# Even mixing phase of a hybrid recurrent trunk, chunks of 64: another order of work on four engines, and block diagonals taken with masks of full height

## The chip, the core and the metric

One core of one Trainium2 chip runs the whole kernel. Times are device microseconds of one execution; a kernel's time is the median of several runs. The engines are PE (TensorE, matrix products and transposes), DVE (VectorE), ACT (ScalarE), POOL (GpSimd) and SP (SyncE, which here only issues transfers). Each engine runs its own instruction list in order and waits on semaphores for the others.

## The reference, cut to what matters

Two layers. The even layer runs retention heads and RWKV-7 heads side by side from one input projection; the odd layer is a gated delta network. The change touches the mixing part of the even layer, for 2048 prompt rows and 8 samples of 8 rows:

```python
def even_layer(h, pos, s_ret, s_rwkv, s_shift, ...):
    p = jnp.einsum('bld,de->ble', rmsnorm(h, norm_w), w_in)     # not in this phase
    ...
    o, s_ret_new = retention_chunked(q, k, v, s_ret)            # 4 heads, q and k rotated
    o_ret = (head_rmsnorm(o) * ret_w) * silu(rg)
    ...
    w = -softplus(-(w0 + tanh(wd) @ w2)) - 0.5                  # low rank
    log_decay = -exp(w);  a = sigmoid(a0 + ad @ a2)
    kk = l2norm(kr * k_k);  kr = kr * (1.0 + (a - 1.0) * k_a)
    # per row and head:  S = S * exp(lw) - (S @ kk) (kk * a)^T + v k^T ;  y = S @ r
    y, s_rwkv_new = rwkv7_recurrence(r, log_decay, kr, vr, kk, a, s_rwkv)
    y = head_groupnorm(y) * ln_w + ln_b + sum(r * kr * r_k) * vr
    out = concatenate([o_ret, y * silu(gb)], -1) @ w_out
    return h + out, ...
```

The recurrence is computed in chunks of 64 rows. Within a chunk the rows depend on each other through a unit lower triangular matrix of 64x64 per head, which is inverted by doubling: blocks of 2, 4, 8, 16 and 32.

## The kernel before

`build` runs four phases in turn: `project_phase` (even), `mix_even_phase`, `project_phase` (odd), `mix_odd_phase`. Only `mix_even_phase` (L594) is changed. It goes over 17 tiles of 128 rows (two chunks of 64 each; the last tile, PT = 16, holds the samples). A loop of steps (L799) is written out once for each engine, and in one step five tiles are in work at different stages: p = t - 1 is projected with the output weights and added to the residual, t goes through the recurrence, n = t + 1 has its triangles inverted and its retention done, m = t + 2 has keys and decays made, q = t + 3 is loaded and goes through the low-rank product. So steady steps have all five, t = 0 has no p, and from t = 14 on there is no q.

The order within a step is the order of the calls in each engine's loop:

- PE (L1905): `values_part` and `from_state` (t), `solve`, `state_of_chunk`, `outputs_of_solved` for the two chunks of t; `level_X(n, b)` and `level_T(n, b)`, the two products of a doubling level b; `key_side`, `turn_q_k`, `ret_scores`, `ret_out`, `ret_delta` (n); `turn_factors`, `sums`, `turn_sums`, `key_scores` (m); `low_rank` (q); `turn_mix` (t), the transposes of the mixed rows. `project(p, part)` is one of eight projection pieces of six 128x512 products each; `beside(count, parts...)` places pieces, or filler products where there is no p yet. Pieces 2, 3, 6 and 7 take half of their weights from a ring of two buffers that SP reloads.
- ACT (L1199): `low_rank_input` (tanh of 64 channels of q, which waits for q's channel load), `log_decays`, `key_factors`, `exponentials` (m), `right_side` (copies the right side of t's system, for which `solve` waits), `level` (copies a level's result), and others.
- DVE (L1485): `mask(n, b)` and `turn_blocks(n, b)` between the products of a level, `decays`, `keys`, `factors`, `lengths`, `low_products` (m; its last part cuts the block diagonals out of `IL` into `ILc`), `solved` and `new_state` (t), `attention` (n), `mixed` and `split_mix` (t, write and split the mixed rows), `residual` (p), `diagonals` (n, copies the inverted blocks into `TF`).
- POOL (L1043): gates, bonus, rotation of queries and keys, the retention half of the mixed rows.
- SP (L859): in each step `load_xs(q)` (the channels of q: first the last block of 128 channels, 64 KB, that `low_rank_input` needs, then the rest), `load_tok(m)`, four ring loads, `load_g(n)` (behind mixed), `store_h(p)` (behind the second residual), `load_x(t)` (behind the end of that store, as there is one buffer). SP's order is not changed.

Of the kernel before, what the change touches and what calls it, by code (L numbers as in the profile page):

```python
# [12 lines left out]
P = 128  # L13
# [4 lines left out]
PT = SEQ // P  # L18
# [539 lines left out]
def even_block_tables():  # L558


    t = np.arange(Q)
    low = [((t[:, None] // seg == t[None, :] // seg) & (t[:, None] < t[None, :])).astype(np.float32) for seg in (P, DEC_T)]
    return np.concatenate([block_tables()] + [np.tile(m, (P // Q, 1)) for m in low], 1)
# [30 lines left out]
def mix_even_phase(nc, t_in, out):  # L594
# [6 lines left out]
    with ctx:  # L601
# [19 lines left out]
        blocks = sb("blocks", [P, 8, Q])  # L621
# [88 lines left out]
        def piece(ap, j):  # L710
# [21 lines left out]
            "lin_ready lora0_ready lora1_ready tanh_ready lw_ready decays_ready exps_ready kk_raw squares_ready k_ready bonus_in "  # L732
# [10 lines left out]
        s_ptc = sem("T_written")  # L743
        s_pass = sem("waits_passed")
# [24 lines left out]
        def level_count(n, b):  # L769


            return LV[n] + levels_of(n).index(b) + 1 if b in levels_of(n) else None

# [151 lines left out]
        def _(pool):  # L925
# [18 lines left out]
            def gate_bonus(t):  # L944
# [5 lines left out]
                if t < PT:  # L950
                    await_chunk(pool, "state_new", t, 0)
# [23 lines left out]
            def scale_queries(n):  # L975
                await_(pool, "qkT_written", n)
                await_(pool, "ret_ready", n - 1)
                if n < PT:
                    await_(pool, "factors_ready", n + 1)
# [56 lines left out]
            nc.gpsimd.memset(TF[:], 0.0)  # L1036
# [6 lines left out]
            for p, t, n, m, q in STEPS:  # L1043
                if t == 0:
                    pool.wait_ge(s_rows, 1)
                if t is not None:
                    weigh_gates(t)
                if m is not None:
                    state_decays(m)
                    bonus(m)  # L1050
                if t is not None:
                    gate_bonus(t)
                if n is not None:
                    scale_queries(n)
                if m is not None:
# [3 lines left out]
                if t is not None:  # L1059
                    mix_retention(t)  # L1060
                if m is not None:
# [14 lines left out]
        def _(act):  # L1076
# [20 lines left out]
            def key_factors(m):  # L1097
# [4 lines left out]
                return last_op  # L1102

            def exponentials(m):
                await_(act, "decays_ready", m)
                if m == PT:
# [92 lines left out]
            for p, t, n, m, q in STEPS:  # L1199
                act.drain()  # L1200
                if m is not None:
                    log_decays(m)
                    key_factors(m)
# [7 lines left out]
                if m is not None:  # L1211
                    exponentials(m)
                if t is not None and t < PT:
# [6 lines left out]
                if t is not None:  # L1220
                    squared_retention(t)
                    outputs_of_values(t)
                if n is not None:
                    level(n, 8)
                if m is not None:
# [2019 lines left out]
```

## Time and profile before

| | |
|---|---|
| median of three runs | 3193.35 us (3190.07 to 3195.15) |
| the profiled execution | 3193.69 us, its span 3191.9 us |
| PE, DVE, ACT, POOL busy over the span | 93%, 57%, 33%, 16% |
| mean granted TensorE clock | 0.963 of 2.4 GHz |
| even mixing phase in the span | about 721 to 1656 us |

The busy times are shares of the whole kernel; the two projection phases keep PE full, so what the changed phase is worth is read from its own stretch. In a row, `b` stands for the eight PSUM banks, the line is that of a helper (L1591 is every product, L1078 every ACT instruction, L1255 most of DVE's), and the operands tell the call: `tokV,MG` is `values_part`, `s_wk,KR` `from_state`, `TA,ILc` a level's X, `XA,TA` its T, `rhs,TF` `solve`, `w_hi,mixT` the first product of a piece, `ident,mix` `turn_mix`, `qkT` `ret_scores`, `s_ret,qsT` the start of `ret_out`, `xs,lora` `low_rank`. On DVE `mixT_lo` is `split_mix`, `x` `residual`, `IL` the start of `low_products`. The number in brackets is idle time ahead of a row and what ended it.

### The profile page before, as it was taken

The numbers are of one execution on the slowest core, as the hardware profiler recorded it, in microseconds if no ns is written. First come the engines' busy times: TensorE is split into PE (matmuls) and PEld (weight loads), VectorE is DVE, ScalarE is ACT, GpSimd is POOL, SyncE is SP. The second block draws the span as 40 slices with busy tenths as digits, with TensorE's granted clock in tenths as the row PEclk, the third lists the DMA queues.
The fourth block names the chain that finished last, engine by engine and source line by source line (L and its number), as shares of the span: only waits on it lengthen the run. The fifth ranks groups of instructions, "written<-read, shape, count | busy, mean of one in ns | idle before, by whom it ended". The sixth has DMA issues, their size and how long they took to land. (4 is left out here: it accounts for less than half of the span.)

```text
span 3191.9 us, 92223 instructions
## 1 busy us (share of the span) xinstructions
PE 2959.6 (93%) x40204; PEld 2666.2 (84%) x40204; DVE 1829.2 (57%) x3806; ACT 1060.9 (33%) x2388; POOL 522.4 (16%) x534
## 2 busy tenths in 40 slices
PE   9999999996878888788789999999997899999998
PEld 9999999996766667666669999999997688888886
DVE  4311222325576666666535337677765778878886
ACT  4211111113343443433228322222222444444441
POOL 0000000002333433333320000000000111111112
PEclk9999999998889999998889999999998999999999
DMA  4221221215233333333344222122213223333333
GB/s 165 95 73 60 72 75 62 69 48 175 73 99 108 113 93 111 104 100 109 102 164 125 86 71 75 61 77 76 75 49 126 101 82 100 98 93 101 95 91 137
DMA packets 222930, 302.26 MB, mean 95 GB/s; under 512 B 32184, under 2 KB 163520, under 8 KB 222528
## 3 DMA queue, kind: packets, MB, share of 16 engines
q1 hardware_dynamic: 213376, 266.41, 25.9%
q0 software_dynamic: 9152, 29.94, 2.9%
q8 instruction: 319, 5.23, 0.7%
q14 instruction: 83, 0.68, 0.1%
HBM read 200.57 MB, written 95.71 MB: 93 GB/s over the span
## 5 line engine op out<-in xcount | busy, mean ns | idle before, releaser
L363 DVE SCALAR_TENSOR_TENSOR po_stage<-po_work,po_cw,po_stage 128x424 f32<-128x424 f32 (+1 forms) x360 | 232.1, 645 | 27.9 <-issue 1.3
L482 PE MATMUL po_ps<-po_xnT_hi,po_w_hi 128*128 128x424 f32 x960 | 205.0, 355 | 0.0
L482 PE MATMUL po_ps<-po_xnT_hi,po_w_lo 128*128 128x424 f32 x960 | 204.4, 355 | 0.0
L482 PE MATMUL po_ps<-po_xnT_lo,po_w_hi 128*128 128x424 f32 x960 | 204.1, 354 | 0.0
L270 ACT ACTIVATE po_work<-po_ps 128x424 f32<-128x424 f32 (+1 forms) x120 | 61.6, 514 | 408.0 <-PE po_ps L482 408.0
L482 PEld LDWEIGHTS po_ps<-po_xnT_hi,po_w_hi 128*128 128x128 f32 x960 | 180.2, 188 | 5.2
L482 PEld LDWEIGHTS po_ps<-po_xnT_hi,po_w_lo 128*128 128x128 f32 x960 | 180.4, 188 | 4.5
L482 PEld LDWEIGHTS po_ps<-po_xnT_lo,po_w_hi 128*128 128x128 f32 x960 | 180.2, 188 | 4.6
L482 PE MATMUL pe_ps<-pe_w_hi,pe_xnT_hi 128*128 128x256 f32 x1088 | 154.1, 284 | 2.7 <-DVE pe_w_lo L382 2.0
L482 PE MATMUL pe_ps<-pe_w_hi,pe_xnT_lo 128*128 128x256 f32 x1088 | 152.7, 283 | 0.0
L482 PE MATMUL pe_ps<-pe_w_lo,pe_xnT_hi 128*128 128x256 f32 x1088 | 152.7, 283 | 0.0
L405 DVE TENSOR_SCALAR pe_stage<-pe_work,pe_cw 128x424 f32<-128x424 f32 (+1 forms) x65 | 28.2, 434 | 208.8 <-ACT pe_work L270 157.7
L482 PEld LDWEIGHTS pe_ps<-pe_w_hi,pe_xnT_hi 128*128 128x128 f32 x1088 | 140.0, 192 | 3.3 <-DVE pe_w_lo L382 2.4
L482 PEld LDWEIGHTS pe_ps<-pe_w_hi,pe_xnT_lo 128*128 128x128 f32 x1088 | 140.4, 192 | 0.0
L482 PEld LDWEIGHTS pe_ps<-pe_w_lo,pe_xnT_hi 128*128 128x128 f32 x1088 | 140.3, 192 | 0.0
L195 POOL DMA_DIRECT2D po_raw<-in_w_in_o x60 | 40.4, 677 | 608.6 <-DVE po_w_lo L382 607.8
L405 DVE TENSOR_SCALAR po_stage<-po_work,po_cw 128x424 f32<-128x424 f32 (+1 forms) x120 | 51.9, 433 | 143.5 <-ACT po_work L270 97.3
L1591 PE MATMUL me_b<-me_w_hi,me_mixT 128*128 128x512 f32 x272 | 123.7, 455 | 5.6 <-DMA me_ring<-scratch_w_lo 3.0
L195 POOL DMA_DIRECT2D pe_raw<-in_w_in_e x56 | 31.2, 557 | 578.6 <-DVE pe_w_lo L382 576.1
L270 ACT ACTIVATE pe_stage<-pe_ps 128x256 f32<-128x256 f32 x102 | 39.2, 384 | 255.4 <-PE pe_ps L482 255.3
L2849 PE MATMUL mo_b<-mo_w_hi,mo_mixT 128*128 128x512 f32 x272 | 118.5, 436 | 0.5
L363 DVE SCALAR_TENSOR_TENSOR pe_stage<-pe_stage,pe_ps 128x256 f32<-128x256 f32 x68 | 28.6, 421 | 157.3 <-ACT pe_stage L270 157.3
(458 smaller groups left out, 7056.1 us busy)
## 6 DMA issues: line engine op xcount, KB each, us to landing
me_ring<-scratch_w_lo SPq DMA_DIRECT2D x68, 512.0 KB, 3.7
mo_c<-scratch_ch_o SPq DMA_DIRECT2D x51, 512.0 KB, 3.5
scratch_ch_o<-po_stage SPq DMA_DIRECT2D x96, 212.0 KB, 1.9
scratch_tok_e<-pe_stage SPq DMA_DIRECT2D x136, 128.0 KB, 1.9
pe_raw<-in_w_in_e POOLq DMA_DIRECT2D x52, 256.0 KB, 3.4
me_xs<-scratch_ch_e SPq DMA_DIRECT2D x17, 768.0 KB, 6.8
po_raw<-in_w_in_o POOLq DMA_DIRECT2D x48, 256.0 KB, 3.8
scratch_ch_e<-pe_stage SPq DMA_DIRECT2D x52, 212.0 KB, 1.9
```

What stands on the lines that cost most here:

```text
L195: eng.dma_start(raw[r % RAW][:, :, 0:n], w_in[:, at:at + HK * n].rearrange("p (k n) -> p k n", k=HK)).then_inc(loaded(r)[0], 16)
L270: return nc.scalar.activation(o, i, f, **kw)
L363: return nc.vector.scalar_tensor_tensor(out=o, in0=a, scalar=s, in1=b, op0=op0, op1=op1)
L405: last = nc.vector.tensor_scalar(o, src, k, None, ALU.mult, ALU.bypass)
L482: last = nc.tensor.matmul(out, left.bitcast(F32R), right.bitcast(F32R), start=(i == 0 and k == 0), stop=(i == 2 and k == KD - 1))
L1591: return nc.tensor.matmul(o, l, r, start=start, stop=stop)
L2849: return nc.tensor.matmul(o, l, r, start=start, stop=stop)
```

## The change

The step loops of all four computing engines are put in another order. Three places show it.

ACT, around the start of a steady step (`th<-b,fix` x8 ends `low_rank`; `xs<-xs` is `low_rank_input`). Before, the middle of a step, with `low_rank_input` between the copies of the levels of 8 and 16:

```order
L1078 ACTIVATE me_dd<-me_osb 128x512
L1078 ACTIVATE me_yw<-me_b 64x512 x2
L1078 ACTIVATE me_TA<-me_b 128x8x32
L1078 ACTIVATE me_sq<-me_kkr 128x512
L1078 ACTIVATE me_xs<-me_xs 64x128
L1078 ACTIVATE me_qkT<-me_b 128x512
L1078 ACTIVATE me_TA<-me_b 128x8x32
```

Now the end of one step and the start of the next:

```order
L1077 ACTIVATE me_th<-me_b,me_fix 128x128 x8
L1077 ACTIVATE me_mixT<-me_b 128x512 x2
L1077 ACTIVATE me_osb<-me_b 128x512
L1077 ACTIVATE me_xs<-me_xs 64x128
L1077 ACTIVATE me_th<-me_th,me_fix 128x512
L1077 ACTIVATE me_rhs<-me_b 64x512
L1077 ACTIVATE me_TA<-me_b 128x8x32
```

`low_rank_input` now stands first in its step, ahead of `log_decays` (`th<-th`) and `right_side` (`rhs`), and the copy of the retention's outputs (`osb`) ends the step.

PE, the start of a steady step before, from the end of the step ahead:

```order
L1591 MATMUL me_b<-me_tv,me_ks 64x128 x4
L1594 MATMUL me_b<-me_ident,me_mix 128x128 x8
L1591 MATMUL me_b<-me_tokV,me_MG 64x64 x32
L1591 MATMUL me_b<-me_s_wk,me_KR 64x128 x8
L1591 MATMUL me_b<-me_TA,me_ILc 32x32 x32
L1591 MATMUL me_b<-me_w_hi,me_mixT 128x512
L1591 MATMUL me_b<-me_w_lo,me_mixT 128x512
L1591 MATMUL me_b<-me_w_hi,me_mixT_lo 128x512
```

And now:

```order
L1589 MATMUL me_b<-me_ident,me_mix 128x128 x8
L1586 MATMUL me_b<-me_s_ret,me_qsT 128x256
L1586 MATMUL me_b<-me_tv,me_att 128x128 x2
L1586 MATMUL me_b<-me_s_ret,me_qsT 128x256
L1586 MATMUL me_b<-me_tv,me_att 128x128 x2
L1586 MATMUL me_b<-me_tv,me_ks 64x128 x4
L1586 MATMUL me_b<-me_TA,me_ILc 32x32 x32
L1586 MATMUL me_b<-me_tokV,me_MG 64x64 x32
L1586 MATMUL me_b<-me_s_wk,me_KR 64x128 x8
L1586 MATMUL me_b<-me_XA,me_TA 32x32 x32
L1586 MATMUL me_b<-me_rhs,me_TF 64x64 x8
L1586 MATMUL me_b<-me_TA,me_ILc 32x32 x32
```

The retention's products now stand between the transposes of `mix` and the next step's `values_part`; no piece stands near the step's start. Over the step, the pieces that were placed one behind nearly every product of a level now stand as 0 (ahead of the second `from_state`), 1 and 2 (behind X16), 3 (behind `turn_factors`), 4 and 5 (behind `key_scores`), 6 and 7 (behind `low_rank`):

```diff
+                beside(6, 0)
                 if t is not None and t < PT:
                     from_state(t, 1)
...
                 if n is not None:
+                    level_X(n, 16)
+                beside(8, 1, 2)
...
                 if m is not None:
                     turn_factors(m)
+                beside(4, 3)
...
+                if m is not None:
+                    key_scores(m)
+                beside(8, 4, 5)
...
+                if n is not None:
+                    ret_scores(n)
+                if q is not None:
+                    low_rank(q)
+                beside(8, 6, 7)
...
                 if t is not None:
                     turn_mix(t)
+                if n is not None:
+                    ret_out(n)
+                    if n < PT:
+                        ret_delta(n)
```

On DVE `low_products` moves ahead of `mixed`, `attention` and both `residual` behind it, and `split_mix` and `ret_state` end the step. The block diagonals are taken with masks over all 128 rows, from a table made longer by six blocks, instead of quarter by quarter; `TF` is written whole and no longer cleared by POOL:

```diff
-                mask = blocks[:, 7 if m == PT else 6, :]
-                for k in range(4):
-                    at = slice(k * Q, (k + 1) * Q)
-                    tt(ILc[at], IL[at, :, k % 2 * Q:k % 2 * Q + Q], bc1(mask[at], H), M)
-                dve.drain()
-                tt(ILc[:], ILc[:], bc1(blocks[:, 5, :], H), AD)
+                j = 10 if m == PT else 8
+                tt(XA[:], IL[:, :, Q:2 * Q], bc1(blocks[:, j + 1, :], H), M)
+                tt(ILc[:], IL[:, :, 0:Q], bc1(blocks[:, j, :], H), M)
+                dve.drain()
+                tt(XA[:], XA[:], bc1(blocks[:, 5, :], H), AD)
+                dve.drain()
+                tt(ILc[:], ILc[:], XA[:], AD)
...
             def diagonals(n):
                 await_chunk(dve, "u_ready", n - 1, 1)
-                for k in range(4):
-                    at = slice(k * Q, (k + 1) * Q)
-                    last_op = nc.vector.tensor_copy(TF[at, :, k % 2 * Q:k % 2 * Q + Q], TA[at, :, 1, :])
+                for k in range(2):
+                    last_op = tt(TF[:, :, k * Q:k * Q + Q], TA[:, :, 1, :], bc1(blocks[:, 12 + k, :], H), M)
```

With the orders some waits change. A level's T on PE now waits for the turned block by a semaphore of its own, ACT's copy of the level of 32 waits for `diagonals`, `keys` waits for `key_factors`, and three waits on POOL go:

```diff
                 pe.wait_ge(s_pxc, level_count(n, b))
+                if b > LEVELS[1]:
+                    pe.wait_ge(s_ptt, turn_count(n, b // 2))
...
                 act.wait_ge(s_pt, level_count(n, b))
+                if b == Q:
+                    await_(act, "diagonals_copied", n)
...
             def exponentials(m):
                 await_(act, "decays_ready", m)
+                await_(act, "fac_ready", m - 1)
...
             def rotate(m):
-                await_(pool, "diagonals_copied", m - 1)
```

## Rows read from the trace of the kernel before

**Rows 1.** Stretches: length; PE, PEld, DVE, ACT, POOL busy us; PEclk, DMA, GB/s

```profile
851.85:901.10 49.25, 39.99 (x998) 32.26 (x999) 32.22 (x67) 20.41 (x48) 18.28 (x20) 0.95 0.25 78
901.10:1500.95 599.85, 497.90 (x11976) 399.49 (x11977) 395.17 (x805) 235.10 (x530) 217.67 (x229) 0.92 0.34 105
1500.95:1551.55 50.60, 41.60 (x982) 33.51 (x983) 32.67 (x69) 14.80 (x28) 17.60 (x19) 0.90 0.30 97
1248.77:1298.03 49.26, 39.05 (x998) 31.14 (x999) 32.74 (x68) 20.50 (x48) 18.28 (x20) 0.97 0.34 106
1298.03:1302.60 4.57, 4.57 (x144) 4.08 (x144) 1.98 (x6) 1.27 (x3) 2.95 (x3) 0.56 0.30 118
```

**Rows 2.** Waits, 850 to 1550 us: who waited for whom, total us, times, longest

```profile
PE me_b L1591 <- issue: 49.3, 33, 3.3
```

**Rows 3.** PE's timeline, two steps: start us, took us, engine, line, operation, tiles, [idle before]

```profile
1248.77 1.16 PE L1591 MATMUL me_b<-me_tokV,me_MG 64*64 64x64 f32 x64 [2.34 <-issue]
...
1251.57 0.50 PE L1591 MATMUL me_b<-me_w_hi,me_mixT 128*128 128x512 f32 x1
...
1253.16 1.14 PE L1591 MATMUL me_b<-me_rhs,me_TF 64*64 64x64 f32 x16
...
1285.44 0.72 PE L1591 MATMUL me_b<-me_qkT 64*128 64x128 f32 x8
...
1288.51 0.67 PE L1591 MATMUL me_b<-me_s_ret,me_qsT 128*128 128x256 f32 x2
...
1290.43 1.16 PE L1591 MATMUL me_b<-me_xs,me_lora 64*128 64x128 f32 x16
...
1294.18 1.06 PE L1594 MATMUL me_b<-me_ident,me_mix 128*128 128x128 f32 x8 [2.00 <-DVE me_G2T L1255]
1298.03 1.99 PE L1591 MATMUL me_b<-me_tokV,me_MG 64*64 64x64 f32 x64 [2.79 <-issue]
```

**Rows 4.** DVE's timeline, the end of the step of t = 10

```profile
1333.43 0.69 DVE L1255 TENSOR_TENSOR me_yw<-me_yw,me_st 128x512 f32<-128x512 f32 x1
...
1338.14 0.23 DVE L1430 RECIPROCAL me_st<-me_st 128x12 f32<-128x12 f32 x1 [0.16 <-issue]
...
1339.14 1.23 DVE L1255 TENSOR_TENSOR me_yw<-me_yw,me_st 128x512 f32<-128x512 f32 x1
...
1341.89 1.63 DVE L1255 TENSOR_TENSOR me_mix<-me_yw,me_Bt 128x512 f32<-128x512 f32 x1
1343.44 0.41 DVE L1255 TENSOR_TENSOR me_IL<-me_b,me_n 128x256 f32<-128x256 f32 x1
...
1344.94 1.70 DVE L1255 TENSOR_TENSOR me_ILc<-me_IL,me_blocks 32x256 f32<-32x256 f32 x4
...
1348.09 1.25 DVE L1255 TENSOR_TENSOR me_mixT_lo<-me_b,me_mixT 128x512 fp32r<-128x512 f32 x2
1349.26 0.67 DVE L1255 TENSOR_TENSOR me_x<-me_x,me_b 128x512 f32<-128x512 f32 x1
```

**Rows 5.** ACT's timeline, the step of t = 10

```profile
1301.95 0.59 ACT L1078 ACTIVATE me_rhs<-me_b 64x512 f32<-64x512 f32 x1 [3.24 <-PE me_b L1591]
...
1323.62 0.30 ACT L1078 ACTIVATE me_xs<-me_xs 64x128 f32<-64x128 f32 x1
...
1347.26 0.72 ACT L1078 ACTIVATE me_th<-me_th,me_fix 128x512 f32<-128x512 f32 x1
```

**Rows 6.** SP's timeline at 1299; then line 809's landing times; a DMA issue

```profile
1299.15 0.33 SPq L853 DMA_DIRECT2D scratch_h<-me_x  x1
1301.85 0.33 SPq L839 DMA_DIRECT2D me_x<-in_x  x1
1302.29 0.67 SPq L809 DMA_DIRECT2D me_xs<-scratch_ch_e  x1
...
DMA to landing us min/median/max: 1.8/4.4/5.7
...
me_ring<-scratch_w_lo SPq DMA_DIRECT2D x68, 512.0 KB, 3.7
```

More of the change, by code:

```diff
@@ L1047, in _ @@
                     weigh_gates(t)
+                    gate_bonus(t)
                 if m is not None:
+                    bonus(m)
                     state_decays(m)
[L1050 to L1055, printed above, removed]
                     rotate(m)
@@ L1496, in _ @@
                 if m is not None:
[L1497 removed]
+                    decays(m)
                 if t == 0:
@@ L1502, in _ @@
                 if m is not None:
-                    decays(m)
-                if n is not None:
-                    turn_blocks(n, 2)
+                    raw_keys(m)
                 if n == 0:
@@ L1554, in _ @@
                     new_ret_state(3)
-                if p is not None and p < PT:
-                    residual(p, 0)
+                if n is not None:
+                    turn_blocks(n, 16)
+                    mask(n, 32)
                 if m is not None:
                     lengths(m)
-                if t is not None:
-                    inverse_roots(t)
                 if n is not None:
-                    attention(n)
-                if t is not None:
-                    mixed(t)
-                if t == PT:
-                    new_wk_state(0)
-                    new_wk_state(1)
+                    diagonals(n)
                 if m is not None:
@@ L1572, in _ @@
                     split_weights(1)
+                if t is not None:
+                    inverse_roots(t)
+                    mixed(t)
+                if t == PT:
+                    new_wk_state(0)
+                    new_wk_state(1)
+                if n is not None:
+                    attention(n)
                 if n == PT:
                     sample_queries()
+                if p is not None and p < PT:
+                    residual(p, 0)
+                    residual(p, 1)
                 if t is not None:
                     split_mix(t)
-                if p is not None and p < PT:
-                    residual(p, 1)
                 if n is not None and n < PT:
@@ L1987, in _ @@
                 if m is not None:
-                    sums(m)
-                    turn_sums(m)
+                    key_scores(m)
+                beside(8, 4, 5)
+                if t == PT:
+                    sample_wk_state(1)
                 if n is not None:
                     ret_scores(n)
-                if m is not None:
-                    key_scores(m)
+                if q is not None:
+                    low_rank(q)
+                beside(8, 6, 7)
+                if t == PT:
+                    sample_wk_state(2)
+                if t is not None:
+                    turn_mix(t)
                 if n is not None:
                     ret_out(n)
-                if q is not None:
-                    low_rank(q)
-                if n is not None and n < PT:
-                    ret_delta(n)
-                if t is not None:
-                    turn_mix(t)
+                    if n < PT:
+                        ret_delta(n)
                 if t == PT:
```

170 lines of the change are left out of this document (73 added, 97 removed).

## The prediction, made before the changed kernel was run

> **What bounds the kernel now.** I first read the busy time by stretch for the even mixing phase (about 721 to 1656 us of the span). Twelve steady steps (t = 2 to 13) take 599.85 us, 49.99 us each; TensorE (PE) is busy 497.90 of these, VectorE (DVE) 395.17, ScalarE (ACT) 235.10, at a mean granted clock of 0.92 [rows 1]. So no engine is full. Step t = 9 was cut out of the same view because little of it is slowed (clock 0.97): its PE is busy 39.05 us [rows 1], which I take as PE's work per step at 2.4 GHz. The other 11 us of a step are idle time and slowed work.
>
> The timeline of PE in that step shows where: 2.00 us before the transposes of mix (turn_mix) and 2.79 us before values_part of the next step [rows 3]. DVE's timeline names the cause: the mix chain from the reciprocal to the end of mix (1338.14 to 1343.52), then low_products up to 1348.09, and only then mixT_lo, for which PE waits; it waits in that chain [rows 4]. So before, the end of a step is a chain through DVE, while the projection pieces (1.59 us each [rows 3]) lie in the first two thirds, where they cover hand-overs. Those idle gaps also bring the granted clock down: values_part, from_state and X2 take 2.80 us at 2.4 GHz (1248.77 to 1251.57) and 4.57, up to the first piece, behind the 2.79 us gap (1298.03 to 1302.60), where the granted clock is 0.56 of full speed, so 1.2 GHz for most of it: 1.8 us lost [rows 1, 3].
>
> **The change, part by part.** I make a paper schedule of one steady step, from the end of key_scores (0) to the end of the next key_scores.
>
> *Late pieces.* After 0, PE has pieces 4 to 7 (4 x 1.59 = 6.4), ret_scores 0.7, then low_rank, ret_delta and ret_out (3.7 together, 1288.51 to 1292.18), turn_mix 1.1; then the next step's X2, values_part and from_state (2.8) and T2 (0.7, as X2): 15.3 us in all [rows 3]. DVE in the same time has low_products, then mixed. low_products took 4.65 us (1343.44 to 1348.09); its four 32-row multiplications (1.70) become two of full height and one more addition, at 0.33 to 0.41 us each by the 128x256 operation in that chain, some 0.1 for a drain: 1.25, so 4.2 [rows 4]. The reciprocal to the end of mix without attention is 0.3 + 4.4 us. So mixed is ready at 8.9. PE reaches turn_mix at 6.4 + 0.7 + 1.1 = 8.2 and waits 0.7 instead of 2.00, and the 2.79 us wait for mixT_lo goes, as ret_out, ret_delta and X2 now stand between. This alone would leave PE nearly dense: 39.05 + 0.7 + some 0.3 of hand-overs + other gaps. The last: the profile puts 49.3 us of PE's idle time in 14 steps on "issue" [rows 2]; 14 gaps of about 2.7 are the wait at values_part, so 0.8 per step is left. A dense step would take 40.9 us.
>
> *diagonals* changes from four copies to two multiplications, on a DVE that waits for key_scores just there: nothing. On POOL gate_bonus and scale_queries change places with other work and rotate moves to the end of the step, behind turn_q_k; POOL is busy 217.67 of the 599.85 us [rows 1], and its half of mix, behind rotate, is wanted at 8.2 to 8.9: nothing, up to 1 us if rotate starts late. The added waits (T waits for the turned block, ACT's TF write for diagonals) fall on work that is done earlier in my schedule: nothing, up to 0.7 us each if DVE is late.
>
> *The wait that the change adds.* low_rank_input(q) is now ACT's first instruction of a step, before log_decays, right_side and the copies of the inverse's levels; before, it ran 25 us into the step (1323.62, 0.30 us [rows 5]). Its input is loaded on SP's queue behind store_h(p) and load_x(t), and SP waits for each. So: h is ready after low_products, mixed, attention and two residuals: 4.2 + 5.4 (1338.14 to 1343.52, attention included) + 1.3 = 10.9 [rows 4]. Store to load_x took 2.70 us (1299.15 to 1301.85), load_x to the channel load 0.44, and that load lands 4.4 us later (median; at least 1.8) [rows 6]. Before, that arrived long before it was wanted. Now two ring loads and the gates' load go out between 6.6 and 9 and can delay the store: by nothing, or by one transfer of 3.7 [rows 6]; I take 0.7, near nothing, since these overlap. The load lands at 10.9 + 2.7 + 0.4 + 4.4 + 0.7 = 19.1. Behind it ACT has low_rank_input 0.3, log_decays 0.7, right_side 0.6 [rows 5]: the right side is ready at 20.7. PE ran dry at 15.3 + 0.7 = 16.0: **4.7 us idle**, and nothing covers it, for piece 0 stands behind solve and state_of_chunk. Queued on PE behind it: all that is left of the step, 39.05 - 15.3 = 23.7 us, with DVE's decays (behind log_decays) in step. So 20.7 + 23.7 + 0.3 + 0.8 = 45.5. The gap is longer than the one of 2.79 that comes with 1.2 GHz now, so I add the 1.8 us that it costs there; bounds 0 and twice that. **47.3 us a step, 2.7 less than now.**
>
> The Trainium skill, "DMA: Bandwidth & Descriptors", section "Anatomy of one DMA", gives a fit (of the gpsimd path) of 2.0 us plus bytes over 436 GB/s. For these 64 KB that makes an estimate of 2.2 us against the row's 4.4, which has load_x in front of it; by the page the step would be 2.2 us shorter and the result some 26 us lower. I go by the row.
>
> The skill also speaks against the masks: "GPSIMD Engine Reference", section "Specifications", says that GpSimd shares its SBUF interfaces with VectorE when a DVE instruction has two SBUF inputs, and copies are exchanged for such. The trace agrees in kind: a multiplication of 128x512 by a broadcast column took 1.23 us at 1339.14, while GpSimd worked, and the subtraction of that form 0.69 at 1333.43 [rows 4]. By it the two in diagonals would double, about 0.4 us a step past their cover, 5 us in all.
>
> *The other steps.* There is no p before t = 1 and no q after t = 13, so the stall is in t = 2 to 13 alone (for t = 1 the load waits for the gates' load only, about 1 us). t = 1: 49.25 to 42, -7. t = 14: 50.60 to 41.5, -9. t = 0 (no pieces yet) and t = 15 (the work on the samples) have other waits: I take -5 and -3, between 0 and the -9 of t = 14 [rows 1]. Prologue and last step: 0, give or take 4.
>
> **Sum**, against the profiled execution (3193.69, at the median of 3193.35): 12 x 2.7 = 32, and 7 + 9 + 5 + 3 = 24: 3193.7 - 56 = **3138**. Its own range: the clock's bounds (0 to 3.6) and the store's (0 to 3.7) put a steady step between 44.8 and 52.1 if all went one way; I take 45.3 to 50.3 for both not at an end together, which is 56 less to 4 more over 12 steps, and 16 to 30 for the others: 3108 to 3182.
>
> **The rivals.**
> *No stall.* If the channel load is there in time, the steady steps are dense: 40.9 to 42 us, 12 x 8 to 9 = 96 to 109, with 24: 3061 to 3074; half a stall (a landing at the 1.8 us minimum, 2.6 less, 44.7 a step) gives about 3106. For it: 4.4 is a median behind load_x, and 1.8 occurs [rows 6]. Against: SP's order isn't changed, and h is ready late in every schedule I can make. Chance 0.14.
> *Slower: the clock doesn't come back.* The stretch behind the stall (two solves, X4 to X16, both state parts, key_side) now has one piece in 13 us instead of five. If the gap and the thin stretch hold 1.2 GHz over all of it, its 12 us of work cost some 10 more than the 1.8 counted: 57.3 us a step, 12 x 7.3 - 24 = 64 slower, 3257. It decides from 52 us a step on (24 lost, 24 won), which is about 5 us more slowed work. For it: mean clock 0.92 now, though pieces fill the gaps [rows 1]; against: t = 9 has 0.97 with several gaps of a microsecond. Chance 0.11, most of it near 3200 to 3230.
> *No change.* Stall and clock together give back just what the end of the step wins: about 51.5 to 52.5 us a step, 3187 to 3200. Chance 0.06.
>
> **How the numbers follow.** Forecast 0.69, rivals 0.14, 0.11, 0.06. The range 3090 to 3188 holds the forecast, the partial stall and the lower part of "no change", and leaves out the dense case and the slower one. 0.2% is 6.4 us, about what a measurement of this kernel can tell from no change. Faster: 0.69 + 0.14 = 0.83, less 0.02 of the forecast's upper end; same 0.07; slower 0.12.
>
> **What would show it.** In the changed profile: ACT's row of me_xs (64x128) first in each step from t = 2 to 13 with an idle time of about 6 us before it, put down to the channel DMA; a PE gap of 4 to 5 us between T2 and the first solve in these steps and none in t = 14; turn_mix with under 1 us of idle ahead; steps of about 47 and of 41 to 42 us. Steady steps all at 41 to 42 say that the load was in time; a clock under 0.85 over the steady steps says that the slower rival holds. What would make it wrong most easily is the landing of that load: each microsecond is 12 us of the result.

## The result, and the profile after

The changed kernel takes 3186.5 us (median, 3171.6 to 3200.1) beside 3196.9 us for the kernel before in the same series (3189.5 to 3213.4): 0.9967 of it, 95% interval 0.9952 to 0.9981. It is faster, by some 10 us where 56 were forecast. 3186.5 lies at the upper end of the range of 3090 to 3188. The profiled execution took 3188.81 us, its span 3186.9 us, so 5.0 us less than the span before.

The stretches of the changed kernel, in the columns of [rows 1]: the steps t = 1, t = 2 to 13 and t = 14, each from its values_part to the next; then, of one steady step, the part from the first solve to the end of key_scores.

```profile
849.15:895.22 46.07, 39.32 (x1002) 32.86 (x999) 33.17 (x65) 19.66 (x44) 19.13 (x20) 0.96 0.30 89
895.22:1502.51 607.29, 504.11 (x11981) 418.50 (x11977) 391.57 (x769) 234.95 (x529) 215.67 (x229) 0.89 0.34 103
1502.51:1550.21 47.70, 41.05 (x984) 33.89 (x983) 33.16 (x67) 16.44 (x32) 18.61 (x20) 0.89 0.35 113
1208.19:1238.70 30.51, 28.34 (x715) 23.73 (x715) 19.21 (x39) 12.37 (x27) 6.30 (x9) 0.81 0.20 59
```

The twelve steady steps went from 599.85 us [rows 1] to 607.29: from 49.99 to 50.61 us each. They did not win 2.7 us, they lost 0.6. What was won lies in the steps around them: t = 0 (from one values_part to the next) 52.32 to 46.50, t = 1 49.25 to 46.07, t = 14 50.60 to 47.70, t = 15 55.32 to 52.96, together 14.3 us; 3.1 went to the prologue, and 1.2 came back behind. 7.4 - 14.3 + 3.1 - 1.2 makes the -5.0 of the spans.

What PE waited for in the twelve steps (us in total, times, longest):

```profile
PE me_b L1586 <- ACT me_rhs L1077: 49.2, 12, 5.3
PE me_b L1586 <- issue: 31.7, 30, 3.5
PE me_b L1589 <- DVE me_mix L1256: 16.2, 11, 1.8
PE me_b L1586 <- DVE me_XA L1358: 3.0, 12, 0.3
```

The 2.79 us ahead of values_part [rows 3] are gone, and 4.1 us a step ahead of the first solve stand in their place. PE's timeline of one step shows this wait, one at turn_mix, and two stops of another kind, in the middle of groups of 32x32 products:

```profile
1204.42 0.34 PE L1586 MATMUL me_b<-me_XA,me_TA 32*32 32x32 f32 x18 [0.71 <-issue]
...
1208.19 1.94 PE L1586 MATMUL me_b<-me_rhs,me_TF 64*64 64x64 f32 x16 [3.42 <-ACT me_rhs L1077]
...
1226.32 0.31 PE L1586 MATMUL me_b<-me_TA,me_ILc 32*32 32x32 f32 x12 [1.68 <-issue]
...
1247.71 1.09 PE L1589 MATMUL me_b<-me_ident,me_mix 128*128 128x128 f32 x8 [1.48 <-DVE me_mix L1256]
```

ACT's timeline at that solve. Before, these three stood 22 and 24 us apart and in another order [rows 5]; now one waits for a transfer, and two queue behind it:

```profile
1206.64 0.31 ACT L1077 ACTIVATE me_xs<-me_xs 64x128 f32<-64x128 f32 x1 [6.25 <-DMA me_xs<-scratch_ch_e]
1206.85 0.71 ACT L1077 ACTIVATE me_th<-me_th,me_fix 128x512 f32<-128x512 f32 x1
1207.47 0.57 ACT L1077 ACTIVATE me_rhs<-me_b 64x512 f32<-64x512 f32 x1
```

SP's timeline shows why the transfer is late, as in [rows 6]: the store of h, then the load of x behind the store's end, then the channels:

```profile
1198.74 0.33 SPq L860 DMA_DIRECT2D scratch_h<-me_x  x1
1202.91 0.33 SPq L846 DMA_DIRECT2D me_x<-in_x  x1
1203.34 0.38 SPq L816 DMA_DIRECT2D me_xs<-scratch_ch_e  x1
```

From that issue to ACT's start are 3.3 us. This step is one of the quick ones: over the twelve steps the load was ready 18.5 to 21.9 us behind the end of key_scores, 20.2 on average, and from the store to the load of x it took 4.2 to 7.1 us, 5.4 on average.

### The profile page after: what moved, and what is told of

Same layout as the page of the kernel before. It is cut to its first block and busy times, and to the rows that moved or that the text cites. A ratio compares the mean times of both kernels' runs of the same rounds, so it can differ in the third digit from the quotient of the medians.

```text
span 3186.9 us, 92181 instructions
## 1 busy us (share of the span) xinstructions
PE 2960.6 (93%) x40194; PEld 2684.3 (84%) x40194; DVE 1825.7 (57%) x3754; ACT 1061.7 (33%) x2388; POOL 524.2 (16%) x533
```

## The experiments

The runs come from several chips, on which the kernel before took 3192.1 to 3204.8 us, so kernels are compared by their ratios, not by their medians: ratios are to the kernel before on the same chip, with 95% intervals. "Step" is the mean of the twelve steady steps, from the stretch view; "busy" is PE's busy time in one of them. The last three columns are waits of PE, total by twelve: for the right side (ACT), at turn_mix (DVE), and "issue". For kernels in the order of before, "issue" also holds the gap at values_part, so it is left out.

| kernel | median us | ratio | step | busy | clock | right side | mix | issue |
|---|---|---|---|---|---|---|---|---|
| before | 3196.9 | 1 | 49.99 | 41.49 | 0.92 | 0 | 1.2 | |
| changed | 3186.5 | 0.9967 (0.9952-0.9981) | 50.61 | 42.01 | 0.89 | 4.1 | 1.4 | 2.6 |
| e1, input late | 3130.3 | 0.9803 (0.9771-0.9835) | 45.72 | 40.09 | 0.95 | 0 | 1.3 | 3.6 |
| e2, load early | 3146.0 | 0.9848 (0.9817-0.9879) | 47.73 | 41.21 | 0.91 | 0 | 1.4 | 4.5 |
| e3, before, input first | 3277.2 | 1.0260 (1.0231-1.0288) | 57.59 | 43.99 | 0.86 | 5.5 | 1.3 | |
| e4, gap filled | 3153.6 | 0.9867 (0.9837-0.9897) | 48.45 | 42.59 | 0.97 | 1.0 | 1.4 | 2.9 |
| e8, piece 0 first | 3188.1 | 0.9956 (0.9943-0.9970) | 50.34 | 42.33 | 0.87 | 2.8 | 1.4 | 1.8 |
| e5, before, masks alone | 3179.8 | 0.9947 (0.9927-0.9966) | 49.73 | 41.63 | 0.93 | 0 | 1.3 | |
| e6, orders alone | 3205.5 | 1.0017 (0.9996-1.0038) | 51.07 | 42.78 | 0.88 | 2.7 | 3.1 | 2.0 |
| e7, pieces spread | 3140.3 | 0.9812 (0.9787-0.9837) | 45.96 | 40.56 | 0.94 | 0 | 1.4 | 3.5 |
| e11, one piece later | 3153.5 | 0.9843 (0.9816-0.9871) | 47.54 | 41.92 | 0.89 | 0 | 0.0 | 5.1 |
| e9, few long products | 3149.7 | 0.9838 (0.9816-0.9860) | 47.69 | 42.70 | 0.92 | 0 | 1.4 | 3.2 |
| e10, many, one corner | 3217.8 | 1.0050 (1.0032-1.0067) | 52.63 | 46.96 | 0.88 | 0 | 1.4 | 3.8 |
| e12, many, four quarters | 3217.4 | 1.0036 (1.0023-1.0050) | 52.11 | 43.29 | 0.88 | 0 | 1.3 | 7.0 |

### Is ACT's wait for the channel load what costs?

**e1**: the changed kernel, low_rank_input behind the copy of the level of 8.

```diff
-                if q is not None:
-                    low_rank_input(q)
...
                 if n is not None:
                     level(n, 8)
+                if q is not None:
+                    low_rank_input(q)
```

> The changed kernel with one call moved on ACT: low_rank_input(q) stands behind the copy of the level of 8 instead of first in the step. Theory A (the wait for the channel load, 4.1 us of PE idle ahead of solve per steady step, and the slowed work behind that gap are what ate the gain): the gap goes, the low clock behind it goes for the most part, steady steps fall from 50.6 to 42 to 44 us, the kernel to 3090 to 3110. Theory B (the stretch with few projection pieces loses the clock and the instruction supply whether or not ACT waits): only the gap goes, the clock stays near 0.89, steps at 46 to 48, the kernel at 3130 to 3160. If the wait is hidden anyway: 3187, no change.

**e2**: ACT's order stays; SP loads the channels of the next q one step ahead, in front of the gates' load and the store.

```diff
+                if t is not None and t >= 1 and q is not None and q + 1 < NT:
+                    load_xs(q + 1)
```

> The changed kernel with ACT's order kept and SP's changed: from t = 1 on the channel load of the next step's q is issued behind the four ring loads, ahead of load_g, store_h and load_x. Theory A: the same result as the run with low_rank_input moved, within 8 us, as the data are there when ACT wants them. If ACT's order by itself (what stands behind low_rank_input) were the cause, the time would stay at 3187.

**e3**: the kernel before, with low_rank_input moved to the first place of ACT's step and nothing else.

```diff
+                if q is not None:
+                    low_rank_input(q)
                 if m is not None:
                     log_decays(m)
...
-                if q is not None:
-                    low_rank_input(q)
```

> The kernel before with low_rank_input(q) put first in ACT's step and nothing else changed. Theory A: right_side waits for the channel load, about 5 us later than now (1308 instead of 1302.5 in the step of t = 10), solve starts some 4 us later, pieces 0 and 1 cover part of it: 3 to 5 us a step over 12 steps, 3225 to 3250. Theory B: the pieces keep PE busy and the clock up there, less than 1 us a step, 3190 to 3205.

**e4**: the changed kernel with 14 products of 128x128 with the identity ahead of the first solve; their output is used by nothing.

```diff
+                if p is not None and q is not None:
+                    await_(pe, "h0_ready", p - 1)
+                    keep_clock(14)
                 if t is not None:
                     solve(t, 0)
```

> The changed kernel with 14 filler products (128x128, into the bank that piece 0 overwrites) between T2 and the first solve in steady steps, where PE waits for ACT; they add work and change no result. Theory A says that the low clock behind the gap comes from the gap: with it filled solve, X4, state_of_chunk and piece 0 run at 2.4 GHz, 3 to 4.5 us a step less, 3135 to 3150, clock 0.95. Theory B says that the clock falls in the thin stretch anyway: 3180 to 3190, or later where the filler outlasts the wait.

Measured, of e1 and e3, the steady steps; then PE's wait for the right side in e3 and in e4:

```profile
892.55:1441.17 548.62, 481.06 (x11980) 399.32 (x11977) 406.14 (x769) 236.25 (x529) 233.63 (x229) 0.95 0.36 114
```

```profile
905.54:1596.65 691.11, 527.86 (x11976) 424.56 (x11977) 395.14 (x805) 235.04 (x533) 215.64 (x229) 0.86 0.29 91
```

```profile
PE me_b L1591 <- ACT me_rhs L1078: 66.2, 12, 6.6
```

```profile
PE me_b L1586 <- ACT me_rhs L1077: 12.0, 10, 1.8
```

Moving one instruction of 0.3 us on ACT takes 4.9 us off a step, and 52 us off the kernel (0.9803 against 0.9967, of some 3192). Moved the other way, in the kernel before, it adds 7.6 us a step. An earlier load (e2) works too, by less. So the wait is shown, from three sides, and its cause with it. The sizes were missed: e1 ended above the 3090 to 3110 of its theory A and at the lower end of theory B, which had a clock of 0.89 where 0.95 came, and e3 ended above its 3225 to 3250. e2 took 15.7 us more than e1, where 8 at most were expected; it has no wait for ACT either, but more "issue" and more slowed work, and why is open.

e4 tells two costs of that wait apart, the idle time and the slowed work behind it. The 14 products take 42.4 us of PE in the twelve steps, 3.5 us a step; without them PE is busy 42.59 - 3.5 = 39.1 us, just the 39.05 of the clean step [rows 1], at a clock of 0.97. So the slowed work of the changed kernel (42.01 - 39.05 = 3.0 us a step) comes with that gap, and goes when PE works through it; the solve behind it took 1.94 us and not the 1.14 of [rows 3].

**e8**: the changed kernel, piece 0 ahead of the first solve instead of ahead of the second from_state.

```diff
+                beside(6, 0)
                 if t is not None:
                     solve(t, 0)
...
-                beside(6, 0)
                 if t is not None and t < PT:
                     from_state(t, 1)
```

> The changed kernel with nothing moved but piece 0 of the projection, which now stands between T2 and the first solve, in the gap where PE waits for the right side; ACT still waits for the channel load first. Theory A (what costs is that PE has nothing to do while ACT waits; the piece's 1.6 us fills the gap): the wait at solve falls from 4.1 to about 2.5 us, and the slowed work behind it shrinks a little: 1.6 to 2.6 us a step, 3155 to 3167. Rival B (the piece is wanted at its old place, where it covered the hand-over ahead of the second from_state): that wait comes back as 1 to 1.5 us there, 3175 to 3187. Rival C (the length of the step is set by the ring from h over the store and load to the next right side, so a filled gap wins nothing): 3180 to 3190 and the idle time shows up elsewhere in the ring.

PE's waits in e8:

```profile
PE me_b L1586 <- ACT me_rhs L1077: 34.0, 12, 3.7
...
PE me_b L1586 <- DVE me_s_wk L1256: 20.1, 12, 1.7
```

The ratio is 0.9956 against 0.9967: no difference. The wait at solve falls by 1.3 us a step, and 1.7 come back at the old place of the piece, where from_state waits for DVE's new state. That is what rival B said: a piece that is moved into a gap opens the one it covered.

Rival C, the ring, holds as well, and the median lies in its range and just above B's. PE's timelines show it when each step is cut in two, at the end of key_scores and at the next first solve (means of t = 2 to 12). In the changed kernel the way from key_scores over DVE, the store, the two loads and ACT to the solve takes 21.7 us, and PE's work from there to the end of key_scores 29.0. In e8 it is 21.5 and 28.9, in e4 21.7 and 27.0. So the end of the load sets when solve starts, whatever PE does ahead of it, and a step becomes shorter only by what shortens the second part, as the clock does in e4, or the way of the load, as e1 does (16.9 and 28.8).

### Is it the masks or the orders?

**e5** is the kernel before with the masks of full height for ILc and TF alone; **e6** is the changed kernel with the quarters back. Of e6:

```diff
-                tt(XA[:], IL[:, :, Q:2 * Q], bc1(blocks[:, j + 1, :], H), M)
-                tt(ILc[:], IL[:, :, 0:Q], bc1(blocks[:, j, :], H), M)
+                for k in range(4):
+                    at = slice(k * Q, (k + 1) * Q)
+                    tt(ILc[at], IL[at, :, k % 2 * Q:k % 2 * Q + Q], bc1(mask[at], H), M)
...
-                for k in range(2):
-                    last_op = tt(TF[:, :, k * Q:k * Q + Q], TA[:, :, 1, :], bc1(blocks[:, 12 + k, :], H), M)
+                for k in range(4):
+                    at = slice(k * Q, (k + 1) * Q)
+                    last_op = nc.vector.tensor_copy(TF[at, :, k % 2 * Q:k % 2 * Q + Q], TA[at, :, 1, :])
```

e5 is the same edit the other way round, in the orders of before.

> The kernel before with the masks of full height alone (block diagonals and TF), all orders as before. The change took this part of low_products at 1.84 us instead of 2.28, and it ends DVE's chain at the end of a step, for which PE waits. Theory A (masks are a small gain, the orders did the rest): 0.3 to 0.45 us a step in 14 steps, so 4 to 6 us less than the kernel before, about 3187 to 3189; the ILc group in the trace falls by some 0.4 us, diagonals stay within 0.2 us. Rival B (the masks carry all of the 10 us that the change won, the orders together nothing): 8 to 12 us less, 3181 to 3185. Rival C (two multiplications of full height beside GpSimd cost more than four copies): within 2 us of before, or above it.

> The changed kernel with the block diagonals and TF taken quarter by quarter as before (POOL clears TF again), all new orders kept. Theory A: mixed is behind low_products in DVE's chain, and PE waits for it at turn_mix (1.35 us a step), so 0.4 us a step come back: 4 to 8 us above the changed kernel, about 3191 to 3195; turn_mix waits 1.7 to 1.9 us. Rival B (masks carry all of the change's 10 us): 10 to 14 us above, at the kernel before or over it. Rival C (the step is tied to the landing of the channel load, so an earlier or later mix moves h and the load with it, but the quarters cost nothing): 0 to 3 us above the changed kernel.

The masks alone give 0.9947, the orders alone 1.0017; in both runs rival B came nearest, though the effect was larger than its 8 to 12 and 10 to 14 us, and theory A fell. All that the change won comes from its small part. e6 shows one way in which it does, on DVE's timeline of a step. First the kernel before, then e6, then e5, then the changed kernel:

```profile
1233.65 1.17 DVE L1372 COPY me_TF<-me_TA 32x256 f32<-32x256 f32 x4
```

```profile
1240.23 2.65 DVE L1374 COPY me_TF<-me_TA 32x256 f32<-32x256 f32 x4
1242.92 0.42 DVE L1257 TENSOR_TENSOR me_IL<-me_b,me_n 128x256 f32<-128x256 f32 x1
```

```profile
1230.43 0.75 DVE L1257 TENSOR_TENSOR me_TF<-me_TA,me_blocks 128x256 f32<-128x256 f32 x2
```

```profile
1237.38 1.31 DVE L1256 TENSOR_TENSOR me_TF<-me_TA,me_blocks 128x256 f32<-128x256 f32 x2
1238.74 0.42 DVE L1256 TENSOR_TENSOR me_IL<-me_b,me_n 128x256 f32<-128x256 f32 x1
```

In the new orders diagonals stand right ahead of low_products, beside rotate on POOL, whose rows run there in the changed kernel:

```profile
1235.34 3.07 POOL L934 TENSOR_TENSOR me_th<-me_tqk,me_rot 128x256 f32<-128x256 f32 x4 [15.56 <-PE me_b L1589]
```

In e5 and in the kernel before, POOL starts rotate only behind diagonals. Beside it the four copies take 2.65 us instead of 1.17, the two multiplications 1.31 instead of 0.75. That POOL is what slows them is read from the timelines, as no run moves rotate alone; in e6 itself the two of the 48 copies that POOL's rows do not meet took 284 and 291 ns, and the mean is 641. So with quarters, DVE's chain to mix is 1.3 us longer there and 0.45 in ILc, and PE's wait at turn_mix goes from 1.35 to 3.1 us, the sum of the two:

```profile
PE me_b L1593 <- DVE me_mix L1257: 37.0, 12, 3.4
```

Most of it comes back at solve (4.1 to 2.7), as the wait for the load is the same ring seen from another place: the way from key_scores to solve grows by 0.6 us, to 22.3. That is 0.5 us a step, some 6 of the 18 us between the spans of e6 and the changed kernel. In e5 the profile has 0.3 us a step and 3.5 in t = 15; the timed runs show more (0.53%). Where the rest lies is open in both.

The Trainium skill, "GPSIMD Engine Reference", section "Specifications", names two kinds of DVE instruction that meet GpSimd at the SBUF interfaces: those with two SBUF inputs, and those in a 2-port mode. The prediction took the first as a point against the masks. The rows agree on it (0.75 to 1.31), but the copies lost more (1.17 to 2.65), which fits the second kind; that these copies ran in such a mode no row here shows.

### What keeps the step at 45.7 us without the stall?

e1 has no wait for ACT left, and is still far from the 41 to 42 us of the prediction's dense step. Its largest wait is "issue", 3.6 us a step. **e7** spreads the first three pieces: piece 0 ahead of the first solve, 1 ahead of the second from_state, 2 behind the level of 16. **e11** puts pieces 2 and 3 one place later, so that three and not two stand behind key_scores. Of e11:

```diff
-                beside(8, 1, 2)
+                beside(4, 1)
...
-                beside(4, 3)
+                beside(4, 2)
...
-                beside(8, 4, 5)
+                beside(12, 3, 4, 5)
```

> The changed kernel with low_rank_input behind the copy of the level of 8 (as in the run that gave 3130), and the first three pieces spread: piece 0 between T2 and the first solve, piece 1 at the old place of piece 0, piece 2 behind the level of 16; pieces 3 to 7 late as before. In that run PE was still idle 5.6 us a step, 2.9 of it short gaps inside the groups of 32x32 products (issue) and 1.35 at turn_mix. Theory A (what is left is hand-overs in the stretch with little work, which a piece in front covers): the idle time falls by 0.5 to 1.5 us a step, 3110 to 3125. Rival B (the gaps inside the groups of small products come with the products themselves, wherever pieces stand): within 6 us of 3130, and the issue gaps of TA,ILc and XA,TA stay at 2 to 3 us a step. Rival C (two pieces behind X16 are needed there, and taking one away opens a wait behind it): 3135 to 3150.

> The version with low_rank_input late (3130 us), with pieces 2 and 3 each one place later: one piece behind the level of 16, one behind turn_factors, three (3, 4, 5) behind key_scores. PE waits there for DVE's mix at turn_mix, 1.35 us a step, and a piece is 1.6 us. Theory A (that wait is what is left of DVE's chain at the end of the step, and a piece covers it): the wait goes to 0.2 us or less, and the step is 0.6 to 1.3 us shorter: 3115 to 3124. Rival B (the piece is missed at its old place, behind the level of 16, where it covered a hand-over and gave the transfers of instructions time): a wait of the same size opens there, 3126 to 3140.

e7 is as fast as e1 (0.9812 against 0.9803), with the same gaps, as its rival B said. e11 does away with the wait at turn_mix and is no faster for it (0.9843, its interval meets e1's), against its theory A, with "issue" at 60.8 us instead of 43.0 in e1 and PE's work slowed more (a clock of 0.89 beside 0.95):

```profile
PE me_b L1586 <- issue: 60.8, 39, 4.5
...
PE me_b L1589 <- DVE me_mix L1256: 0.5, 1, 0.5
```

What these gaps are, e1's timeline and its transfers show. PE stops at 1077.96 us, 20 rows into a group of 64, and goes on at 1081.62; between, in the stretch 1079 to 1081 us, one packet of 16 KB of the queue named instruction moves (1079.36 to 1080.29 in its record):

```profile
1077.58 0.38 PE L1586 MATMUL me_b<-me_XA,me_TA 32*32 32x32 f32 x20
1081.62 0.58 PE L1586 MATMUL me_b<-me_XA,me_TA 32*32 32x32 f32 x44 [3.66 <-issue]
```

```profile
q8 instruction: 1, 0.02, 2.9%
```

All 44 such gaps of e1's steady steps, and all 30 of the changed kernel's, end 1.2 to 1.6 us after the end of a packet of this queue. In the kernel before, it is 19 of 31, with 0.9 us a step; the others are the waits ahead of values_part. The number of packets is the same in the three kernels, 319 in the whole run; what differs is how fast PE uses one up. Each product stands as two rows in the trace, and 128 rows are a packet's content, as e12 will show. Of all stretches of 128 rows in the steady steps, without their "issue" idle, 7.5% take less than 3.3 us in the kernel before, 31% in the changed kernel, 35% in e1 and 27% in e7, while no two packets begin less than 3.2 us apart. That gaps and packets meet can still be chance, so **e9**, **e10** and **e12** add the same time of PE to e1 at one place, ahead of the first solve, as few instructions or as many. The outputs of what is added are used by nothing.

```diff
+                if p is not None and q is not None:
+                    await_(pe, "h0_ready", p - 1)
+                    keep_clock(6)
                 if t is not None:
                     solve(t, 0)
```

That is e9, with six products of 128x128. e10 and e12 have 64 products of 32x32 in their place:

```diff
-                    keep_clock(6)
+                    small_products(64)
```

> First of a pair that differ in the number of PE's instructions alone. It is the version with low_rank_input late (3130 us in its run) with six more products of 128x128 with the identity, into a bank that nothing reads just then, ahead of the first solve of each steady step: 12 rows of 0.126 us each, 1.5 us of PE a step, with few instructions. What it tells apart: in the traces every gap of PE inside a group of 32x32 products ends 1.2 to 1.5 us behind the end of a 16 KB transfer of the instruction queue. Theory A (there PE waits for its own instructions): long products give the transfers time, so part of the 1.5 us comes back: 0.3 to 1.2 us a step over that version, 3134 to 3145, and the issue gaps fall by 0.3 us a step or more. Rival B (the gaps have another cause and the transfers only fall into them): the whole 1.5 us a step is added, 3146 to 3152.

> Second of the pair: the same place and about the same time of PE (1.5 us a step), as 64 products of 32x32: 128 rows of some 0.012 us and as many weight loads, which is the content of one more 16 KB transfer of instructions in each steady step. Theory A (PE waits for its own instructions wherever products are so short that it uses them up faster than a transfer brings new ones; the traces show no two such transfers less than 3.4 us apart): 2 to 3.4 us a step and more issue gaps (1 to 2 us a step more than in the version without them), 12 to 30 us above its partner with few long products, 3155 to 3175. Rival B: within 4 us of the partner, issue gaps as there. In the trace of A's case the instruction queue moves about one transfer a step more.

> The second of the pair again, since its added products turned out to be unlike those of a level: all 64 went to one and the same 32x32 corner and took 42 ns of PE a row (64.2 us for 1536 rows), against 12 to 14 ns for the rows of a level's products (44.1 us for 3072 in the partner's profile), which go round the four quarters of the array. Here the 64 products of 32x32 go round the four quarters and the eight heads' columns, as a level's do: 128 rows at 12 to 14 ns, 1.5 to 1.8 us of PE a step, as the six long products of the partner (3149.7 us, 0.9838 of before). Theory A (PE waits for its own instructions; these are one more transfer of 16 KB a step): 0.8 to 2 us a step above the partner, 10 to 24 us, ratio 0.987 to 0.991, with more idle time put down to issue (0.5 to 1.5 us a step more). Rival B (what costs is PE's own time for these products alone): the added rows take 12 to 14 ns, the issue gaps stay at 3.3 us a step, ratio 0.982 to 0.986, within 5 us of the partner.

The added products in the steady steps (busy, mean ns of one | idle ahead of them) in e9, then e10, then e12, and under each the packets of the instruction queue:

```profile
L1586 PE MATMUL me_b<-me_ident 128*128 128x128 f32 x144 | 21.0, 300 | 0.0
...
q8 instruction: 96, 1.57, 1.2%
```

```profile
L1586 PE MATMUL me_b<-me_ident 32*32 32x32 f32 x1536 | 64.2, 207 | 14.4 <-issue 14.4
...
q8 instruction: 107, 1.75, 1.2%
```

```profile
L1586 PE MATMUL me_b<-me_ident 32*32 32x32 f32 x1536 | 19.4, 200 | 31.6 <-issue 31.6
...
q8 instruction: 106, 1.74, 1.2%
```

e9 by itself decides nothing: its median of 3149.7 lies in rival B's range, while by ratio it is some 11 us behind e1, with 21.0 us of work added, and "issue" fell by 0.4 us a step, as theory A had it. e10 is no clean partner: all its products go to one corner of 32x32, and took 42 ns a row, so it ended above both theories' ranges. That is 5.4 us for 128 rows, more than the 3.2 us that packets are at least apart, and its issue gaps, 45.1 us, stay near e9's. e12 is a clean one: 19.4 us of PE against e9's 21.0. It is some 64 us slower all the same (1.0036 / 0.9838 = 1.020), with ten more packets in twelve steps, and its issue gaps went from 38.5 to 84.5 us; of e9, then e12:

```profile
PE me_b L1586 <- issue: 38.5, 33, 2.1
```

```profile
PE me_b L1586 <- issue: 84.5, 52, 4.6
```

So PE waits for its own instructions. Theory A holds; its size, 10 to 24 us, was put two and a half times too low or more. In the twelve steady steps e12 is 53 us longer, 46 of it in these gaps and 7 in PE's busy time, at a clock of 0.88 beside 0.92; most of the rest lies in t = 1, 14 and 15. The longest of these stops, in e12's timeline:

```profile
1165.46 0.42 PE L1586 MATMUL me_b<-me_XA,me_TA 32*32 32x32 f32 x28 [1.96 <-issue]
1165.70 0.19 PE L1586 MATMUL me_b<-me_ident 32*32 32x32 f32 x1
1165.71 0.20 PE L1586 MATMUL me_b<-me_XA,me_TA 32*32 32x32 f32 x3
1165.73 1.03 PE L1586 MATMUL me_b<-me_ident 32*32 32x32 f32 x96
1171.40 0.64 PE L1586 MATMUL me_b<-me_ident 32*32 32x32 f32 x31 [4.64 <-issue]
```

Between the two stops are 28 + 1 + 3 + 96 = 128 rows, with a weight load each: 256 instructions, used up in 1.3 us. The packet that ended the first stop came at 1163.21, the next at 1168.88, 5.7 us later. The Trainium skill, "Runtime: NRT & Kernel Launch", section "Instruction fetch mechanics", says that an engine's instructions come in blocks of 16 KiB, 256 of them, and that crossing from one to the next is mostly hidden. The first is what the rows count; the second does not hold here, where a crossing costs up to 4.64 us, and the measurement decides.

## Why the prediction was wrong, step by step

**The stall: right, its load later than taken.** The channel load was forecast ready at 19.1 us behind key_scores and PE idle 4.7 us; on average it was 20.2 (3.5 us from issue to ACT's start where 4.4 was taken, but store to load_x 5.4 instead of 2.7 + 0.7) and 4.1 us (49.2 / 12). It has the place, the cause and the steps that were named; t = 14 has none. e1, e2 and e3 confirm it. That the idle time is not longer, with a later load, comes from PE being late too, by 1.4 us of "issue" and the longer wait at turn_mix.

**The late pieces and the mix chain: right in kind.** The wait ahead of values_part went; mixed was ready at 8.96 us (forecast 8.9). PE came to turn_mix at 7.5 instead of 8.2 and waited 1.35 instead of 0.7.

**"So 0.8 per step is left": this step failed.** The prediction took PE's "issue" idle outside values_part from [rows 2] and carried it over as a constant. It is 2.6 us a step in the changed kernel and 3.6 in e1. With a piece behind nearly every product of a level, as before, PE uses its instructions slowly enough to hide most of the transfers (7.5% of the stretches of 128 rows are short ones, against 31% now); the change puts the pieces at the end, and the short products side by side. That this order alone makes the gaps is argued: no run puts the pieces back alone, and e7, which spreads three of the eight, still has 3.5. While the stall is there, only the 1.3 us between solve and key_scores lengthen a step, as the other part lies ahead of solve, where PE would wait for the load anyway. In t = 1 and t = 14, and without the stall, all of it counts.

**The clock's 1.8 us: this step failed by more, in its size.** Slowed work is 3.0 us a step in the sum below, inside the bounds of 0 to 3.6 that were given. From solve to key_scores PE is busy 27.2 us a step where 23.7 + 1.8 were counted, at a mean granted clock of 0.84 (0.81 over the 30.5 us of the step shown); in e4, at 0.95, it is 24.6. The slower rival's mechanism, 1.2 GHz over the thin stretch, is there in part; its size is not.

**The sum of a step.** Forecast: 39.05 of work, 4.7 + 0.7 + 0.3 + 0.8 idle, 1.8 slowed: 47.3. Measured: 39.05, 4.1 + 1.35 + 0.5 + 2.6 idle, 3.0 slowed: 50.6. This says where PE's time went; what sets the step are the two parts of the ring (e8). Solve started at 21.7 us behind key_scores, not at 20.7: 1.0 more. The rest took 29.0, not 23.7 + 0.3 + 0.8 + 1.8 = 26.6: 1.7 more in slowed work, 0.5 in "issue" and 0.15 in hand-overs. The difference, 3.3 us over twelve steps, is 40 of the missing 51 us (56 against the spans' 5.0).

**"diagonals ... nothing": failed, in sign as well.** Copies that were covered before would have stood in DVE's chain at 2.65 us in the new orders; the masks keep that at 1.31, just ended when key_scores ends. Masks were costed by the work before, not by where the change puts diagonals and what POOL does there. As the orders alone are no faster than the kernel before (e6), and the part that wins was taken at nothing, it is luck that the forecast has the sign right.

**The other steps.** t = 0 and t = 15 came out as taken (-5.8 and -2.4 for -5 and -3). t = 1 won 3.2 for 7, and t = 14 2.9 for 9, though neither has the stall: 4.8 and 3.7 us of "issue" and 1.5 and 2.4 at turn_mix stand in them. It is the failed 0.8 again; in t = 14, with PE busy 41.05 us at a clock of 0.89, slowed work and the mix chain make up the other half. The prologue lost 3.1, within the 4 allowed.

**The rivals.** What happened is nearest to "no change" (chance 0.06): the stall and what comes with it give back what the end of the step wins, at 50.6 us a step where that rival had 51.5 to 52.5. It put this down to stall and clock together, and in the steady steps they are the larger part; the instruction gaps, which it did not have, add to them there and in t = 1 and 14. "No stall" was forecast at 3061 to 3074; e1 made it come true, and it is 3130, mostly because of these gaps: its steps have 3.6 us of "issue" where 0.8 was counted, and take 45.7 us, not 41 to 42.

## What to carry to other kernels

Ahead of moving an instruction to the front of an in-order queue, ask what it waits for and who stands behind it: 0.3 us of work that is wanted much later cost 52 us there. Long matrix products are cover for more than hand-overs, since dense groups of small ones use up PE's instructions faster than they come; read "issue" gaps in the middle of a group beside the instruction queue's transfers, and count instructions as a cost of their own when pieces are moved. Where a change of order comes together with a small rewrite, time each alone: here the rewrite held the whole gain, and the orders had none until one instruction was moved back (e1, 3130.3 us, the fastest of all these kernels). In a ring over several engines, filling the time ahead of the wait wins nothing by itself (e8); shorten the way that the wait is for, or the work behind it.

## What the runs showed of the hardware that was not expected

- PE's instruction supply: one more block of 16 KB in each of thirteen steps (t = 1 to 13) cost some 64 us (e12 against e9), 4.4 us in each of the steady ones, while PE's own work for it was that of its partner. No two of these packets began less than 3.2 us apart in any of the traces, and one packet's content, 128 rows with their loads, was used up in 1.3 us.
- Rows of 32x32 products take 12.6 ns each when they go round the four quarters and the columns of eight heads (19.4 us / 1536) and 42 ns when all go to one corner and one place in PSUM (64.2 / 1536); which of the two costs is not told apart.
- DVE beside GpSimd: copies of 32x256 went from 283 to 641 ns (13.6 us / 48 to 30.8 / 48), multiplications of 128x256 from 0.38 to 0.67 us (9.0 us / 24 in e5, 16.1 / 24 in the changed kernel). In the steady steps of the kernel before, operations of 128x512 on two SBUF tiles took 0.69 us clear of POOL's rows and 1.37 beside them; with one input in PSUM they took 0.69 and 0.67.
- PE's slowed work follows one gap: when it was filled with products of no use, 3.5 us a step, the granted clock went from 0.89 to 0.97 and the step became 2.2 us shorter (e4).
